# Block-diagonal gates as 64-channel products in four quarters of the array

## The chip, the cores and the metric

One core of a Trainium2 chip runs one inference step of a small diffusion backbone: 512 latent tokens and 128 context tokens, width 1024, float32 throughout. The metric is device time in microseconds. Three timed runs of the kernel before gave 560.26, 560.46 and 561.13; the median is 560.46.

TensorE (PE) makes products and writes them to a product buffer, ScalarE (ACT) and VectorE (DVE) take them from there, GpSimd (POOL) does some elementwise work, and SyncE (SP) issues the transfers.

## The reference, cut to what matters

The change touches the recurrent half of the token mixer. A projection gives the recurrence input `xl` (512 channels) and others; `xl` goes through a four-tap convolution, and two gates per direction are made from it by weight blocks of 64 x 64 channels:

```python
h = rmsnorm(x, norm1_g) * (1.0 + scale1) + shift1
xl, yl, q, k, v, og, gdn = jnp.split(h @ w_in, IN_SPLITS, axis=-1)
xc = centred_conv(xl, conv_w, conv_b)                  # 512 channels
xb = xc.reshape(B, T, 8, 64)
lr = einsum('btnc,sncd->sbtnd', xb, lru_wr) + lru_br   # s = 0, 1: forward, backward
li = einsum('btnc,sncd->sbtnd', xb, lru_wi) + lru_bi
log_a = 8 * sigmoid(lr) * log_sigmoid(lam);  a = exp(log_a)
b = sqrt(1 - a * a) * sigmoid(li) * xc
h[t] = a[t] * h[t-1] + b[t]                            # scan, forward and backward
```

`q`, `k`, `v` and the decays from `gdn` feed a gated linear attention; then come an output projection and a mixture of 16 experts. The modulation vectors (`shift`, `scale`, `gate`) are products of a conditioning vector with a large matrix, made in twelve parts.

## The kernel before

All 640 tokens are kept with channels on the 128 partitions, so 512 channels are four tiles `ch` = 0 to 3 of 128 channels. `hT` (in the profile `r`) holds the normed input, eight tiles of 128. One projection of 128 output channels (`project`, L1267) is eight steps, each a 128 x 128 weight times 512 and then 128 columns (`wide`, L1209). Its name is the product's: `xl0` to `xl3`, `k0`, `k1`, `q0`, `q1`; `gd` is the projection for the decays, `g0` to `g3` the decays themselves, `v0` to `v4` the values by token tile.

The gates of tile `ch` and direction `s` are `lr{ch}{s}0` and `lr{ch}{s}1`. Two blocks of 64 channels lie in one 128 x 128 weight in `lruw` with zeros in the other two quarters, and each gate is one `wide` product over `xc[:, ch]` (`gates`, L1275).

Every engine runs a list of its own, written by hand, and waits on semaphores. Products go through a ring of three buffers of `ps` (`ring`, `place`, `start` at L1189): a product waits until the one three places ahead of it in the list has been taken. `order` says in which order products are made and by whom they are taken ("A" ScalarE, "D" VectorE); the counts in `made` and `took` come from it. The modulation parts `ad{j}` are taken by ScalarE and turned on PE (`aT{j}`), and the turned ones are taken by VectorE (`take_mod`, L1718).

PE's order around the change: `xl0`, `xl1`, `xl2`; gates of tile 0; `xl3`; gates of tile 1; `ad4`, `ad5`; `gd`; `k0`; `g0` to `g3`; `aT4`, `aT5`; `k1`; gates of tiles 2 and 3; `q0`, `q1`; `ad6`, `ad7`; `v0`; `aT6`, `aT7`; `v1`; `ad8`, `ad9`; `v2` and so on.

VectorE's order: convolutions of tiles 0, 1, 2; gate input of tile 0; convolution of tile 3 (which needs `xl3`); gate input of tile 1; its half of adding the shift to `hT` (L1797; ScalarE does the other half); recurrence of tiles 0 and 1 (`recur`, L1831); `aT4`, `aT5`; the decays' sums; gate inputs of tiles 2 and 3; recurrence of tiles 2 and 3; two `differences` (L1891) for the attention; `aT6`, `aT7`. `gd` needs the shifted `hT`.

ScalarE takes gates with a tanh (`take_gates`, L967), then makes the decays of two tiles (`decays`, L974, which waits for the last gate) and the roots (`input_scales`), and copies the `q` and `k` products.

SP's queue: the gate weights are loaded into `lruw` at L577. Weight parts `a4` and `a5` (2 MB each) come next, and then the `qk` weights as four tiles of 512 KB (`load_tile`, L559), of which tile 0 waits for `adx`, tile 1 for `xl1`, tile 2 for `xl2` and tile 3 for `xl3`, since they go where the `xl` weights lie.

Of the kernel before, what the change touches and what calls it, by code (L numbers as in the profile page):

```python
# [12 lines left out]
P = 128  # L13
# [7 lines left out]
def hybrid_step(nc, x_prompt, x_sample, state_lru, state_gla, c, c_ctx, ada_w, ada_b, norm1_g, w_in,  # L21
# [4 lines left out]
    NS = x_sample.shape[1]  # L26
# [38 lines left out]
    with ctx:  # L65
# [36 lines left out]

        bcum = tmp[:, 12 * N:16 * N].rearrange("p (g n) -> p g n", g=4)
# [210 lines left out]

        def gates_order(ch):
            return [(f"lr{ch}{s}{w}", "A") for s in range(2) for w in range(2)]

        def adaln(*js):  # L320
            return [(f"ad{j}", "A") for j in js]

        def turned(*js):
            return [(f"aT{j}", "D") for j in js]

        order += gates_order(0) + [("xl3", "A")] + gates_order(1)
        order += adaln(4, 5) + [("gd", "A"), ("k0", "A")]
        order += [(f"g{g}", "A") for g in range(4)] + turned(4, 5) + [("k1", "A")] + gates_order(2) + gates_order(3)
        order += [("q0", "A"), ("q1", "A")] + adaln(6, 7)
        order += [("v0", "A")] + turned(6, 7) + [("v1", "A")] + adaln(8, 9)  # L330
# [14 lines left out]
        for t in range(NT - 1):  # L345
            ring += [f"mx{t + 1}", f"hh{t}"]
        ring += [f"hh{NT - 1}"]
        place = {name: n for n, name in enumerate(ring)}

# [47 lines left out]
        gdw_in = sem("gdw_in")  # L397
        lruw_in = sem("lruw_in")
        piece_in = [sem(f"piece_in{i}") for i in range(3)]
        tile_in = [sem(f"tile_in{i}") for i in range(4)]  # L400
# [64 lines left out]
        lfin_ready = sem("lfin_ready")  # L465
        lfinT = sem("lfinT")
        lfin_t_out = sem("lfin_t_out")
        outs = sem("outs")
# [81 lines left out]
        def _(sp):  # L550
# [82 lines left out]
            sp.dma_start(fing, final_g.rearrange("(a n) -> a n", a=1).to_broadcast([P, D])).then_inc(fg_in, 16)  # L633
            sp.wait_ge(lfin_t_out, 1)
            sp.dma_start(state_lru_new[0, 0].rearrange("s (c n) -> (s c) n", n=P), lfin_t[:, :]).then_inc(outs, 16)
# [226 lines left out]
        def _(act):  # L862
# [103 lines left out]

            def take_gates(ch):  # L967
                for s in range(2):
                    for w, dst in enumerate((tau, ix)):
                        b = 8 * w + 4 * s + ch  # L970
                        A(dst[:, 2 * (ch % 2) + s, :], ready(f"lr{ch}{s}{w}")[:, 0:N], ACT.Tanh, bias=hb[:, b:b + 1], scale=0.5) \  # L971
                            .then_inc(took["A"], 1)

            def decays(h):  # L974
                act.wait_ge(took["A"], count(f"lr{2 * h + 1}11")[1])
                for j in range(4):
                    if h == 0 and j == 2:
                        A(gd[:, :], ready("gd")[:, 0:N], ACT.Copy).then_inc(took["A"], 1)
                    m = 4 * (j % 2) + 2 * h + j // 2
                    A(av[:, j, :], tau[:, j, :], ACT.Exp, bias=lam[:, 3, m:m + 1], scale=lam[:, 3, m:m + 1])  # L980
                    chain(A(tau[:, j, :], tau[:, j, :], ACT.Tanh, bias=lam[:, 4, m:m + 1], scale=lam[:, 4, m:m + 1]))
# [57 lines left out]
            act.wait_ge(lam_ready, 1)  # L1039
            take_gates(0)  # L1040
            take_xl(3)
            take_gates(1)
            shift_rows()
# [142 lines left out]
        def _(pe):  # L1186
            mm = nc.tensor.matmul

            def start(name):  # L1189

                if name in turned_keys:
                    wait_taken(pe, f"kT{int(name[2:]) - 1}" if name != "kT0" else "aTx")
                    return product(name)
                if name in turned_heads:
                    t = int(name[2:])
                    if t >= 2:
                        wait_taken(pe, f"oT{t - 2}")
                    return product(name)
                if name in aside:
                    same = [m for m in aside if aside[m] == aside[name]]  # L1200
                    if same.index(name):
                        wait_taken(pe, same[same.index(name) - 1])
                    return product(name)
                n = place[name]
                if n >= RING:
                    wait_taken(pe, ring[n - RING])
                return product(name)
# [111 lines left out]
            pe.wait_ge(lruw_in, 16 * 8)  # L1319
            gates(0, 0)  # L1320
            gates(0, 1)
            project("xl3", weights("xl"), 3 * P)
            gates(1, 0)
            gates(1, 1)
            two_of(modulation, 4)
# [18 lines left out]

            for ch in (2, 3):
                gates(ch, 0)
                gates(ch, 1)
            wait_tile(pe, "qk", 0)
            project("q0", weights("qk"), 0)
            wait_tile(pe, "qk", 1)  # L1350
            project("q1", weights("qk"), P)
            two_of(modulation, 6)
# [13 lines left out]
            for g in range(4):  # L1366
# [23 lines left out]
                if g == 3:  # L1390
                    pe.wait_ge(mod_out, 3)
                    nc.tensor.transpose(ms[0:8 * KD, 0, 0:P], A2[:, :, :].rearrange("p a k -> p (a k)"), ident[:, :]).then_inc(rowsT, 1)
                    pe.wait_ge(lfin_ready, 8)
                    nc.tensor.transpose(ms[0:8, 0, P:2 * P], lfin[:, :], ident[:, :]).then_inc(lfinT, 1)
                for name, chunks in ((f"kvA{g}", range(SC)), (f"kvB{g}", range(SC, NC))):
# [21 lines left out]
            pe.wait_ge(att_ready, HEADS)  # L1417
            pe.wait_ge(rows_t_out, 1)
            pe.wait_ge(lfin_t_out, 1)

# [264 lines left out]
        def _(dve):  # L1685
# [275 lines left out]
            for g in range(4):  # L1961
# [5 lines left out]
                if g == 3:  # L1967
                    dve.wait_ge(rowsT, 1)
                    dve.wait_ge(lfinT, 1)
                    V.tensor_copy(rows_t[:, :], ms[0:8 * KD, 0, 0:P]).then_inc(rows_t_out, 1)  # L1970
                    V.tensor_copy(lfin_t[:, :], ms[0:8, 0, P:2 * P]).then_inc(lfin_t_out, 1)
                carry(g)
# [500 lines left out]
```

## Time and profile before

| | us |
|---|---|
| median of three runs | 560.46 |
| span of the profiled execution | 558.1 |
| PE busy | 520.2 (93%) |
| DVE busy | 288.1 (52%) |
| ACT busy | 193.5 (35%) |
| POOL busy | 87.7 (16%) |

The profile is of one execution. Its span runs from the first to the last instruction; the timed runs include what lies around it. A busy time adds up an engine's instructions, and PE's matmuls overlap by their filling and draining, so the distance from the start of one group to the start of the next tells their cost better than the sum of their durations. A float32 product appears as two records. In a row of PE, `64*128` is the part of the array that is used (rows * columns), and `64x128` the moving operand. The engine behind `<-` in brackets is the one whose work ended an idle time.

### The profile page before, as it was taken

Reading aid. Unit: us, or ns where it says so; the run is one execution under the profiler, and the core shown is the slowest. Engines: PE = TensorE matmul, PEld = TensorE weight load, DVE = VectorE, ACT = ScalarE, POOL = GpSimd, SP = SyncE. Lnnn points to the kernel's source line nnn. Section 1 sums busy time; section 2 is a strip of 40 time slices with the busy share of each in tenths; the row PEclk is TensorE's granted clock in tenths of the full one; section 3 lists DMA queues with packets and bytes.
Section 4 is the critical chain, followed back from the end, with each engine's and each line's share of the span. In section 5 each row is a group of like instructions: output and inputs, shape, how many; then the busy total and the mean of one; then the engine's idle time right before and its main releaser. Section 6 shows DMA issues by size and latency. Waiting matters only on the chain.

```text
span 558.1 us, 7642 instructions
## 1 busy us (share of the span) xinstructions
PE 520.2 (93%) x2924; PEld 262.6 (47%) x2924; DVE 288.1 (52%) x629; ACT 193.5 (35%) x357; POOL 87.7 (16%) x100
## 2 busy tenths in 40 slices
PE   3899999999999999999999999987999999999980
PEld 2445545554443666555645555553534454333320
DVE  4521754949520393411153654557556656656661
ACT  6322279993321231243432211221000154334450
POOL 4000000000430211000000000004022255442423
PEclk9999999999999999999999999988999999999995
DMA  8997646104680960440004492469989999999521
GB/s 321 387 289 225 203 138 239 38 1 136 241 301 1 287 222 2 129 158 0 1 1 145 135 400 111 152 239 305 394 309 370 410 411 412 401 381 389 195 90 70
DMA packets 62327, 120.52 MB, mean 216 GB/s; under 512 B 11649, under 2 KB 29394, under 8 KB 60626
## 3 DMA queue, kind: packets, MB, share of 16 engines
q1 hardware_dynamic: 54088, 104.23, 52.6%
q0 software_dynamic: 8064, 15.75, 7.7%
q8 instruction: 24, 0.39, 0.3%
q14 instruction: 13, 0.11, 0.1%
q10 hardware_dynamic: 138, 0.04, 0.0%
HBM read 112.36 MB, written 21.27 MB: 239 GB/s over the span
## 4 chain that ended last, share of the span: by engine, by line
PE 58%; DVE 3%; DMA 2%; ACT 1%; issue 1%; POOL 0%; SPq 0%; POOLq 0%; ACTq 0%; DVEq 0%
PE ps L1499 12%; PE ms L1599 12%; PE ps L1212 11%; PE ps L1633 5%; PE ms L1595 5%; PE ps L1629 2%; PE ps L1572 2%; PE ms L1472 1%; PE ps L1613 1%; DMA sg<-in_state_gla_dram 1%; PE ps L1439 1%; DMA mixT<-h_rows,slot_tok 1%; PE ps L1429 1%; PE ps L1382 1%; PE ps L1463 1%
## 5 line engine op out<-in xcount | busy, mean ns | idle before, releaser
L1212 PE MATMUL ps<-r,wring 128*128 128x512 f32 (+1 forms) x512 | 143.5, 436 | 1.5 <-ACT mixT L998 0.9
L1212 PEld LDWEIGHTS ps<-r,wring 128*128 128x128 f32 x512 | 78.9, 191 | 67.3 <-issue 66.9
L1499 PE MATMUL ps<-wring,mixT 128*128 128x512 f32 x160 | 72.3, 598 | 0.3 <-DVE mixT L1996 0.3
L1599 PE MATMUL ms<-wring,tmp 128*32 128x512 f32 x288 | 66.3, 599 | 0.0
L772 POOL DMA_INDIRECT mixT<-h_rows,slot_tok x13 | 17.2, 1322 | 181.2 <-DVE slot_tok L2158 170.8
L1499 PEld LDWEIGHTS ps<-wring,mixT 128*128 128x128 f32 x160 | 29.2, 190 | 31.2 <-issue 31.2
L1286 PE MATMUL ps<-wring,r 128*128 128x512 f32 x80 | 35.6, 598 | 0.5 <-issue 0.5
L1144 ACT ACTIVATE tmp<-ms 128x256 f32<-128x256 f32 x13 | 5.0, 383 | 77.6 <-PE ms L1599 48.9
L1117 ACT ACTIVATE gd<-xres 128x512 f32<-128x512 f32 x10 | 6.3, 630 | 56.7 <-DVE xres L2035 56.7
L1286 PEld LDWEIGHTS ps<-wring,r 128*128 128x128 f32 x80 | 14.8, 190 | 19.9 <-issue 19.8
L1155 ACT ACTIVATE tmp<-xres 128x512 f32<-128x512 f32 x20 | 12.6, 630 | 33.2 <-DVE xres L2345 33.2
L2341 DVE TENSOR_TENSOR tmp<-ps,tmp 128x512 f32<-128x512 f32 x24 | 16.6, 692 | 13.4 <-PE ps L1633 8.8
L1599 PE MATMUL ms<-r,tmp 128*32 128x512 f32 x144 | 22.9, 624 | 0.2 <-DVE tmp L2212 0.2
L1599 PEld LDWEIGHTS ms<-wring,tmp 128*32 128x32 f32 x288 | 15.9, 110 | 12.5 <-issue 12.1
L1599 PE MATMUL ms<-tmp 128*32 128x512 f32 x144 | 21.7, 594 | 0.0
L1996 DVE TENSOR_TENSOR mixT<-mixT,gd 128x640 f32<-128x640 f32 x4 | 3.3, 826 | 34.5 <-ACT gd L1091 34.5
L1212 PE MATMUL ps<-tmp 128*128 128x512 f32 (+1 forms) x64 | 18.1, 436 | 0.6 <-ACT tmp L971 0.5
L1633 PE MATMUL ps<-mixT,gd 128*32 128x512 f32 x72 | 18.1, 594 | 0.0
L1633 PE MATMUL ps<-wring,gd 128*32 128x512 f32 x96 | 18.1, 592 | 0.0
L790 POOL DMA_INDIRECT residual_rows<-xres,back_row x10 | 9.9, 988 | 51.3 <-DVE xres L2345 51.0
L1572 PE MATMUL ps<-ident,mixT 128*128 128x128 f32 x104 | 15.0, 287 | 2.7 <-DMA mixT<-h_rows,slot_tok 2.7
L2345 DVE TENSOR_TENSOR xres<-xres,tmp 128x512 f32<-128x512 f32 x24 | 16.6, 692 | 0.8
(380 smaller groups left out, 845.5 us busy)
## 6 DMA issues: line engine op xcount, KB each, us to landing
wring<-in_ada_w_dram SPq DMA_DIRECT2D x12, 2048.0 KB, 10.9
wring<-in_exp_w_dram SPq DMA_DIRECT2D x7, 2048.0 KB, 12.6
wring<-in_w_in_dram SPq DMA_DIRECT2D x16, 512.0 KB, 4.8
r<-in_exp_w_dram SPq DMA_DIRECT2D x4, 2048.0 KB, 13.1
wring<-in_exp_w_dram SPq DMA_DIRECT2D x8, 1024.0 KB, 7.0
tmp<-in_exp_w_dram SPq DMA_DIRECT2D x4, 2048.0 KB, 15.3
wring<-in_w_out_dram SPq DMA_DIRECT2D x2, 2048.0 KB, 12.2
vtok<-in_exp_w_dram SPq DMA_DIRECT2D x4, 1024.0 KB, 11.3
```

Source lines behind the costliest of these rows:

```text
L772: pool.indirect_dma_start(gx[:, b, :], None, h2_d[:, :], rows_at(slot_tok[:, e:e + 1]), bounds_check=N - 1, oob_is_err=False).then_inc(gx_ ...
L1155: A(sq[:, cols], xr[:, u % 3, cols], ACT.Square, accum_out=un[:, h, u:u + 1]).then_inc(z_sum, 1)
L1212: i = mm(d, lhsT, r, start=first, stop=last)
L1286: i = mm(dst[:, 0:512], hT[:, k, t * P:(t + 1) * P], w[:, k, :], start=(k == 0), stop=(k == KD - 1))
L1499: i = mm(product(f"mx{t}")[:, half * 512:(half + 1) * 512], mixT[:, k, t * P:(t + 1) * P], w[:, k, :], start=(k == 0), stop=(k == KD - 1))
L1572: i = nc.tensor.transpose(ps[:, 0, k * P:(k + 1) * P], step_of(gx[:, u % 3, :], k), ident[:, :])
L1595: i = mm(ms[:, b, :], xgT[:, b, k, :], e13[load_slot[own]][:, k, :], start=(k == 0), stop=(k == KD - 1))
L1599: i = mm(ms[r:r + 32, b, :], xgT[:, b, k, r:r + 32], w[:, k, :], start=(k == 0), stop=(k == KD - 1), skip_group_check=True)
L1629: i = mm(ps[:, 2, cols], aT[:, b, k, :], e2_steps[load2_slot[own]][k][:, cols], start=(k == 0), stop=(k == DC - 1))
L1633: i = mm(ps[r:r + 32, 2, cols], aT[:, b, k, r:r + 32], w[:, cols], start=(k == 0), stop=(k == DC - 1), skip_group_check=True)
L2341: tt_(g, ps[:, 2, cols], g, ALU.mult).then_inc(y_taken, 1)
L2345: tt_(xr[:, u % 3, cols], xr[:, u % 3, cols], g, ALU.add).then_inc(z_half, 1)
```

## The change

Each gate is made as two products of 64 x 64, one for each half of the tile, and the two gates of a direction together use the four quarters of the array: the first gate the quarters on the diagonal, the second the other two. For that the second gate's weights lie in exchanged partition halves, and it reads a copy of the convolved tile in which the two halves of 64 partitions are exchanged (`xswap`). The copy is made by two transfers per tile on SP's queue, after the third of the four `qk` tiles (tile 3 of the channels after the fourth). It goes to memory that is free at that time: the convolution inputs of tiles 0 and 1, and the `q` tiles.

The order changes with it. Between the pairs of gates stand parts of a projection: `xl3` by two steps ahead of each of the first four pairs, `q0` and `q1` by four steps between the last ones. A projection that is not finished keeps its place in the ring (`hold`). ScalarE takes `lr10*` ahead of `xl3` and `q0` ahead of tile 3's gates, and copies `q1` in the midst of the second decays.

Apart from this, two semaphores for the transposed final states are merged into others.

```diff
+        xswap = [xlp[:, 0, 0:N], xlp[:, 1, 0:N], q[:, 0, :], q[:, 1, :]]
...
-        order += gates_order(0) + [("xl3", "A")] + gates_order(1)
+        order += gates_order(0) + gates_order(1, [0]) + [("xl3", "A")] + gates_order(1, [1])
...
+        def hold(name, firsts):
+
+            ring.remove(name)
+            ring.insert(ring.index(firsts[0]), name)
+            for first in firsts[1:]:
+                ring.insert(ring.index(first), f"held:{name}")
...
-                        sp.dma_start(lruw[half * LB:(half + 1) * LB, wn, s, :, half * LB:(half + 1) * LB],
+                        at_rows = half if wn == 0 else 1 - half
+                        sp.dma_start(lruw[at_rows * LB:(at_rows + 1) * LB, wn, s, :, half * LB:(half + 1) * LB],
...
-            for i in range(4):
+            def swap_halves(ch):
+
+                sp.wait_ge(conv_ready, ch + 1)
+                if ch >= 2:
+                    sp.wait_ge(swapped[ch % 2], 32)
+                for half in range(2):
+                    sp.dma_start(xswap[ch][half * LB:(half + 1) * LB, :], xc[(1 - half) * LB:(2 - half) * LB, ch, :]) \
+                        .then_inc(swapped[ch % 2], 16)
+
+            for i in range(3):
                 load_tile("qk", i)
+            for ch in range(3):
+                swap_halves(ch)
+            load_tile("qk", 3)
+            swap_halves(3)
...
+                    if h == 1 and j == 2:
+                        take_q(1)
...
             take_gates(2)
+            take_q(0)
             take_gates(3)
             decays(1)
             input_scales()
-            take_q(0)
-            take_q(1)
...
-                for w in range(2):
-                    wide(start(f"lr{ch}{s}{w}"), lruw[:, w, s, ch, :], xc[:, ch, :], True, True).then_inc(product_ready, 1)
+                pe.wait_ge(swapped[ch % 2], 32 * (ch // 2 + 1))
+                dsts = [start(f"lr{ch}{s}{w}") for w in range(2)]
+                srcs = [xc[:, ch, :], xswap[ch]]
+                for cols in (slice(0, NS), slice(NS, N)):
+                    for w in range(2):
+                        for half in range(2):
+                            outs_at = slice(half * LB, (half + 1) * LB)
+                            rows_at = outs_at if w == 0 else slice((1 - half) * LB, (2 - half) * LB)
+                            i = mm(dsts[w][outs_at, cols], lruw[rows_at, w, s, ch, outs_at], srcs[w][rows_at, cols],
+                                   start=True, stop=True, skip_group_check=True)
+                        if cols.stop == N:
+                            i.then_inc(product_ready, 1)
```

How it stands on PE behind `xl2`, before (`tmp` holds `xc` and `lruw`; `r` is `hT`; all products of `xl2` are above):

```order
L1212 MATMUL ps<-tmp 128x512 [waits act_took,conv_ready,lruw_in]
L1212 MATMUL ps<-tmp 128x128
L1212 MATMUL ps<-tmp 128x512 [waits act_took]
L1212 MATMUL ps<-tmp 128x128
L1212 MATMUL ps<-tmp 128x512 [waits act_took,conv_ready]
```

and in the changed kernel:

```order
L1240 MATMUL ps<-r,wring 128x512 [waits act_took,lruw_in]
L1240 MATMUL ps<-r,wring 128x128
L1240 MATMUL ps<-r,wring 128x512
L1240 MATMUL ps<-r,wring 128x128
L1314 MATMUL ps<-tmp 64x512 [waits act_took,swapped0,conv_ready]
L1314 MATMUL ps<-tmp 64x512 x3
L1314 MATMUL ps<-tmp 64x128 x4
L1240 MATMUL ps<-r,wring 128x512 [waits act_took]
```

The gates have moved behind two steps of `xl3`, and the first of them now also waits for the copy (`swapped0`).

On PE behind `k1`, before (eight such pairs of rows, and then `q0`):

```order
L1212 MATMUL ps<-tmp 128x512 [waits dve_took,conv_ready]
L1212 MATMUL ps<-tmp 128x128
L1212 MATMUL ps<-tmp 128x512 [waits dve_took]
...
L1212 MATMUL ps<-tmp 128x512 [waits act_took]
L1212 MATMUL ps<-tmp 128x128
L1212 MATMUL ps<-r,wring 128x512 [waits act_took,tile_in0]
```

and in the changed kernel (the copies of tiles 2 and 3 are in `qk`):

```order
L1314 MATMUL ps<-tmp 64x512 [waits dve_took,swapped0,conv_ready]
L1314 MATMUL ps<-tmp 64x512
L1314 MATMUL ps<-qk,tmp 64x512 x2
L1314 MATMUL ps<-tmp 64x128 x2
L1314 MATMUL ps<-qk,tmp 64x128 x2
L1240 MATMUL ps<-r,wring 128x512 [waits act_took,tile_in0]
...
L1314 MATMUL ps<-tmp 64x512 [waits act_took,swapped0,conv_ready]
...
L1240 MATMUL ps<-r,wring 128x512 [waits act_took]
```

All of `q0` and the first half of `q1` now stand ahead of the last pair of gates; before, they stood behind it.

On SP's queue, before, from the weight parts `a4` and `a5`:

```order
L588 DMA rw<-in_router_ew_dram 128x8x16
L557 DMA wring<-in_ada_w_dram 128x8x512 [waits product_ready] x2
L563 DMA wring<-in_w_in_dram 128x8x128 [waits product_ready] x4
L557 DMA wring<-in_ada_w_dram 128x8x512 [waits product_ready] x2
L563 DMA wring<-in_w_in_dram 128x8x128 [waits product_ready] x4
```

and in the changed kernel (`tmp<-tmp` are the copies of tiles 0 and 1, `qk<-tmp` those of 2 and 3):

```order
L569 DMA wring<-in_ada_w_dram 128x8x512 [waits product_ready] x2
L575 DMA wring<-in_w_in_dram 128x8x128 [waits product_ready] x3
L610 DMA tmp<-tmp 64x640 [waits conv_ready]
L610 DMA tmp<-tmp 64x640
L610 DMA qk<-tmp 64x640 [waits swapped0,conv_ready]
L610 DMA qk<-tmp 64x640
L575 DMA wring<-in_w_in_dram 128x8x128 [waits product_ready]
L610 DMA qk<-tmp 64x640 [waits swapped1,conv_ready]
L610 DMA qk<-tmp 64x640
L569 DMA wring<-in_ada_w_dram 128x8x512 [waits product_ready] x2
```

The copies stand between the third and the fourth `qk` tile, those of tile 3 behind the fourth.

## Rows read from the trace of the kernel before

**Rows 1.** The page: busy time of PE; its granted clock in 40 slices
```profile
PE 520.2 (93%) x2924; PEld 262.6 (47%) x2924; DVE 288.1 (52%) x629; ACT 193.5 (35%) x357; POOL 87.7 (16%) x100
...
PEclk9999999999999999999999999988999999999995
```

**Rows 2.** PE in order of time (start us, us, instruction xcount [idle before]), 59 to 140
```profile
59.02 4.49 PE L1212 MATMUL ps<-tmp 128*128 128x512 f32 x16
63.35 8.82 PE L1212 MATMUL ps<-r,wring 128*128 128x512 f32 x32
72.00 4.49 PE L1212 MATMUL ps<-tmp 128*128 128x512 f32 x16
76.42 3.64 PE L1229 MATMUL ps<-wring,cs 128*32 128x512 f32 x32
81.04 2.40 PE L1332 MATMUL ps<-r,wgd 128*32 128x512 f32 x32 [0.98 <-issue]
...
106.53 3.48 PE L1212 MATMUL ps<-tmp 128*128 128x512 f32 x12
110.55 5.67 PE L1212 MATMUL ps<-tmp 128*128 128x512 f32 x20 [0.53 <-ACT tmp L971]
...
133.46 3.64 PE L1229 MATMUL ps<-wring,cs 128*32 128x512 f32 x32
```

**Rows 3.** PE in order of time, half a projection and 64x64 products
```profile
197.85 4.59 PE L1212 MATMUL ps<-r,wring 128*128 128x512 f32 x16
202.38 1.32 PE L1403 MATMUL ps<-vtok,tmp 64*64 64x128 f32 x40
203.63 0.70 PE L1212 MATMUL ps<-r,wring 128*128 128x512 f32 x1
```

**Rows 4.** Line L563, second and third `qk` tile: issue (ns, start us), landing
```profile
L563 SPq DMA_DIRECT2D wring<-in_w_in_dram x1: 2415/2415/2415, 54.9 to 54.9; - x1
...
DMA to landing us min/median/max: 9.6/9.6/9.6
...
L563 SPq DMA_DIRECT2D wring<-in_w_in_dram x1: 1628/1628/1628, 59.2 to 59.2; - x1
...
DMA to landing us min/median/max: 6.8/6.8/6.8
```

**Rows 5.** Line L577, the eight loads of gate weights to 64 partitions
```profile
DMA to landing us min/median/max: 5.0/6.1/7.9
```

**Rows 6.** DVE in order of time, convolution to shift, and second recurrence
```profile
73.18 0.63 DVE L1816 TENSOR_SCALAR tmp<-tmp,smT 128x664 f32<-128x664 f32 x1 [6.67 <-ACT tmp L950]
...
80.31 0.29 DVE L1801 TENSOR_SCALAR r<-r,mod 128x128 f32<-128x128 f32 x1
...
125.77 0.82 DVE L1836 SCALAR_TENSOR_TENSOR tmp<-tmp 128x640 f32<-128x640 f32 x1 [7.38 <-ACT tmp L986]
...
143.24 0.82 DVE L1902 TENSOR_TENSOR tmp<-tmp 128x640 f32<-128x640 f32 x1
145.19 0.19 DVE L1722 TENSOR_REDUCE mod<-ps 128x8 f32<-128x32 f32 x1 [1.13 <-PE ps L1236]
```

**Rows 7.** ACT in order of time, `k1` to the second decays
```profile
107.71 0.68 ACT L989 ACTIVATE qk<-ps 128x640 f32<-128x640 f32 x1
...
116.26 0.79 ACT L971 ACTIVATE tmp<-ps,hb 128x640 f32<-128x640 f32 x1 [0.29 <-PE ps L1212]
117.09 0.92 ACT L980 ACTIVATE tmp<-tmp,lam 128x640 f32<-128x640 f32 x1
```

**Rows 8.** PE in order of time, modulation parts 8 and 9
```profile
152.47 3.64 PE L1229 MATMUL ps<-wring,cs 128*32 128x512 f32 x32
```

**Rows 9.** PE in order of time, an idle in the last third
```profile
384.09 1.42 PE L1572 MATMUL ps<-ident,mixT 128*128 128x128 f32 x8 [2.74 <-DMA mixT<-h_rows,slot_tok]
```

**Rows 10.** Windows behind it: us, busy times, then PE's granted clock, DMA share, GB/s
```profile
385.00:386.00 1.00, 0.82 (x7) 0.33 (x10) 0.96 (x3) 0.45 (x1) 0.89 (x1) 0.50 0.82 295
...
388.00:389.00 1.00, 1.00 (x12) 0.31 (x8) 0.88 (x4) 0.00 (x0) 0.96 (x1) 0.81 0.85 283
```

More of the change, by code:

```diff
@@ L315, in hybrid_step, with gates_order @@
         modulations = [2, 3, 0, 1, "x"] + list(range(4, 12))
-        def gates_order(ch):
-            return [(f"lr{ch}{s}{w}", "A") for s in range(2) for w in range(2)]
+        def gates_order(ch, ss=range(2)):
+            return [(f"lr{ch}{s}{w}", "A") for s in ss for w in range(2)]
         def adaln(*js):
@@ L324, in turned @@
             return [(f"aT{j}", "D") for j in js]
-        order += gates_order(0) + [("xl3", "A")] + gates_order(1)
+        order += gates_order(0) + gates_order(1, [0]) + [("xl3", "A")] + gates_order(1, [1])
         order += adaln(4, 5) + [("gd", "A"), ("k0", "A")]
-        order += [(f"g{g}", "A") for g in range(4)] + turned(4, 5) + [("k1", "A")] + gates_order(2) + gates_order(3)
-        order += [("q0", "A"), ("q1", "A")] + adaln(6, 7)
+        order += [(f"g{g}", "A") for g in range(4)] + turned(4, 5) + [("k1", "A")] + gates_order(2)
+        order += [("q0", "A")] + gates_order(3) + [("q1", "A")] + adaln(6, 7)
         order += [("v0", "A")] + turned(6, 7) + [("v1", "A")] + adaln(8, 9)
@@ L347, in hybrid_step @@
         ring += [f"hh{NT - 1}"]
+        def hold(name, firsts):
[3 more added lines that the diff above has]
+                ring.insert(ring.index(first), f"held:{name}")
+        hold("xl3", ["lr000", "lr010", "lr100", "lr110"])
+        hold("q0", ["lr210", "lr300"])
+        hold("q1", ["lr310", "ad6"])
         place = {name: n for n, name in enumerate(ring)}
@@ L398, in hybrid_step @@
         lruw_in = sem("lruw_in")
+        swapped = [sem(f"swapped{i}") for i in range(2)]
         piece_in = [sem(f"piece_in{i}") for i in range(3)]
@@ L465, in hybrid_step @@
         lfin_ready = sem("lfin_ready")
-        lfinT = sem("lfinT")
-        lfin_t_out = sem("lfin_t_out")
         outs = sem("outs")
@@ L633, in _ @@
             sp.dma_start(fing, final_g.rearrange("(a n) -> a n", a=1).to_broadcast([P, D])).then_inc(fg_in, 16)
-            sp.wait_ge(lfin_t_out, 1)
+            sp.wait_ge(rows_t_out, 2)
             sp.dma_start(state_lru_new[0, 0].rearrange("s (c n) -> (s c) n", n=P), lfin_t[:, :]).then_inc(outs, 16)
@@ L965, in shift_rows, with take_gates @@
                 i.then_inc(hT_ready, 1)
-            def take_gates(ch):
-                for s in range(2):
+            def take_gates(ch, ss=range(2)):
+                for s in ss:
                     for w, dst in enumerate((tau, ix)):
@@ L1040, in _ @@
             take_gates(0)
+            take_gates(1, [0])
             take_xl(3)
-            take_gates(1)
+            take_gates(1, [1])
             shift_rows()
@@ L1205, in start @@
                 if n >= RING:
-                    wait_taken(pe, ring[n - RING])
+                    wait_taken(pe, ring[n - RING].split(":")[-1])
                 return product(name)
@@ L1319, in _ @@
             pe.wait_ge(lruw_in, 16 * 8)
[L1320 to L1324, printed above, removed]
+            for n, (ch, s) in enumerate(((0, 0), (0, 1), (1, 0), (1, 1))):
+                project("xl3", weights("xl"), 3 * P, range(2 * n, 2 * n + 2))
+                gates(ch, s)
             two_of(modulation, 4)
@@ L1343, in _ @@
             project("k1", weights("qk"), QK + P)
-            for ch in (2, 3):
-                gates(ch, 0)
-                gates(ch, 1)
+            gates(2, 0)
             wait_tile(pe, "qk", 0)
-            project("q0", weights("qk"), 0)
+            project("q0", weights("qk"), 0, range(0, 4))
+            gates(2, 1)
+            project("q0", weights("qk"), 0, range(4, KD))
+            gates(3, 0)
             wait_tile(pe, "qk", 1)
-            project("q1", weights("qk"), P)
+            project("q1", weights("qk"), P, range(0, 4))
+            gates(3, 1)
+            project("q1", weights("qk"), P, range(4, KD))
             two_of(modulation, 6)
@@ L1393, in _ @@
                     pe.wait_ge(lfin_ready, 8)
-                    nc.tensor.transpose(ms[0:8, 0, P:2 * P], lfin[:, :], ident[:, :]).then_inc(lfinT, 1)
+                    nc.tensor.transpose(ms[0:8, 0, P:2 * P], lfin[:, :], ident[:, :]).then_inc(rowsT, 1)
                 for name, chunks in ((f"kvA{g}", range(SC)), (f"kvB{g}", range(SC, NC))):
@@ L1417, in _ @@
             pe.wait_ge(att_ready, HEADS)
-            pe.wait_ge(rows_t_out, 1)
-            pe.wait_ge(lfin_t_out, 1)
+            pe.wait_ge(rows_t_out, 2)
             def attend(t):
@@ L1967, in _ @@
                 if g == 3:
-                    dve.wait_ge(rowsT, 1)
-                    dve.wait_ge(lfinT, 1)
+                    dve.wait_ge(rowsT, 2)
                     V.tensor_copy(rows_t[:, :], ms[0:8 * KD, 0, 0:P]).then_inc(rows_t_out, 1)
-                    V.tensor_copy(lfin_t[:, :], ms[0:8, 0, P:2 * P]).then_inc(lfin_t_out, 1)
+                    V.tensor_copy(lfin_t[:, :], ms[0:8, 0, P:2 * P]).then_inc(rows_t_out, 1)
                 carry(g)
```

## Prediction

> **What bounds the kernel now.** I read first the page's busy times: TensorE (PE) is busy for 93% of the span at a granted clock of nine tenths or more in 37 of 40 slices [rows 1]. The reader is to see that PE sets the pace, so what matters is when PE can go on. Next I read PE in order of time over the stretch that the change touches [rows 2]: four stretches of gates and projections follow each other with two gaps, 0.98 us ahead of the gate projection gd at 81.04 and half a microsecond inside the gates of channels 2 and 3. Any wait that the change adds there is therefore paid in full unless PE work is moved over it. Last I read who feeds PE there: the transfers of SP's queue [rows 4, 5], VectorE [rows 6] and ScalarE [rows 7].
>
> **The change, part by part.**
>
> *The gates' own time.* Four gates of 640 columns take PE from 59.02 to 63.35 and again from 72.00 to 76.42 [rows 2]: 8.75 us for four pairs, 2.19 a pair. A pair in quarters is 2 gates x 2 halves x 640 = 2,560 moving columns of 64x64 tiles. The trace has just that amount: 20 such products of 128 columns (two records each) stand at 202.38 and the next work starts at 203.63, so 1.25 us. The projection ahead of it, also 2,560 columns but on the whole array, took 4.53 [rows 3]. So four quarters do run side by side. Half a projection inside an undisturbed one costs 8.65 / 2 = 4.33 (63.35 to 72.00), and 4.53 between small tiles: 0.20 for the two switches. A pair with its switches is 1.45, 0.74 less than now, 5.9 us over eight pairs. A projection step costs 8.65 / 8 = 1.08. All of this is PE time; whether it reaches the end depends on the waits below.
>
> The reservation is that in the row every other product goes to the other half of the product buffer, as the two row halves of the array do; in the change the two halves of one gate come from different row halves and go to one buffer. No row shows that, and it is a rival below. The Trainium skill, "TensorEngine Tiling (Array Packing)", section "Restrictions and Gotchas", says that different row tiles cannot access the same PSUM bank at once. By that rule the two halves of each gate would run one after the other; by the row they would not.
>
> *First wait: the copy with exchanged halves.* It is made by two transfers per channel on SP's queue, behind the third of four weight tiles. Before, that tile was issued at 59.2 and its issue took 1.63, so the copies of channel 0 cannot be issued before 60.8. The second tile, issued at 54.9, landed after 9.6 at 64.5; the third after 6.8 at 66.0 [rows 4]: they land one after the other, 512 KB in 1.5 us. A copy of 128 x 640 x 4 bytes = 328 KB behind them lands 1.0 later, at 67.0. The nearest transfers of 64 partitions landed 5.0 to 7.9 after issue [rows 5], which gives 65.8 to 68.7. I take 67.0. PE, done with xl2 at 59.02, has only two steps of xl3 to do (2.16) and stands at 61.2: it waits 5.8 (4.6 to 7.5). Behind the waiting product the other six steps of xl3 are queued, and behind those VectorE.
>
> *Second wait: the shift.* xl3 now ends after three pairs and six steps: 67.0 + 3 x 1.45 + 6 x 1.08 = 77.8, where it was 72.00: 5.8 later. VectorE then convolves channel 3, scales its input and adds the shift: 73.18 to 80.60 before, 8.6 behind xl3's end [rows 6], and nothing of that is changed; so 86.4. gd waits for it and goes from 81.04 to about 86.4: **5.4 later** (4.2 to 7.1). PE is ready at 77.8 + 1.45 + 3.64 for two modulations = 82.9 and waits 3.5. The saving of the first four pairs is thus all lost here: it lies in front of a chain that starts at xl3's end. The modulations that covered that chain still stand there, but the gates that helped to cover it are now ahead of xl3's last steps.
>
> *Third wait: the second recurrence.* From gd to the end of k1 PE's order is unchanged, so I count from that end (106.53 before). ScalarE takes k1 from 107.71 for 0.68, 1.9 behind it [rows 7]; q0 needs that buffer. Then: four steps of q0 (4.33) to 6.2, a pair 7.7, q0's rest 12.0, a pair 13.5, half of q1 17.8, the last pair 19.3, the rest of q1 23.6. PE reached the modulations at 133.46, 26.9 behind: 3.3 gained. But the last gate was taken at 116.26 in 0.79 and the decays started at 117.09, 10.6 behind k1; now the last pair ends at 19.3, and two takings of about 0.8 bring the decays to 21.0, plus as much as k1's copy, 0.68, for q1's, which now stands between the decays [rows 7]: 11.1 later. The decays, roots and VectorE's recurrence are unchanged (start 125.77, the differences behind it end at 144.06 [rows 6]): now 37.5 + 11.1 = 48.6 behind k1. Only then does VectorE take the turned modulation aT6, whose buffer modulation 8 needs. Before, VectorE stood waiting for aT6 and took it at 145.19 in 0.19 [rows 6]; modulation 8 started at 152.47, 45.9 behind k1 [rows 8]. Now it can start at 48.6 + 0.2 + 0.1 = 48.9, although PE is there at 45.9 - 3.3 = 42.6: PE waits 6.3, and the net is **3.0 later**. The bounds are 2 and 4 (1 us for the takings and the copy). The slack of about 7 us that VectorE had there is less than the 11.1 that the interleaving costs it.
>
> *The clock.* PE now idles 5.8, 3.5 and 6.3 us. In the trace one idle of 2.74 ended at 384.09 [rows 9]; from 385.0 the granted clock was 0.50, that is 1.2 GHz in place of 2.4, until 388.4 (0.50 in three windows from 385 on and 0.81 in the fourth [rows 10]). Half of 3.4 is 1.7 us lost. Three such are 5.1; without any, 0. In two of the three the idle goes on for longer than the 3.6 from its start to the fall, so part of the low stretch passes unused. I take 4.0.
>
> *At no cost.* Two semaphores become one at the transposed final states; the weights of the second gate land in exchanged rows by the same eight transfers; the copies of channels 1 to 3 land several pairs ahead of their use. The later issue of the fourth tile and of modulations 6 and 7 is hidden by the 25 us of gd, k0 and the decay products; without that cover each would cost its wait.
>
> *The sum.* 5.4 + 3.0 + 4.0 = 12.4 on a span of 558.1 is 570.5. The profiled execution's span is 2.4 below the median of the timed runs, 560.46, which lies around the span; so I add it: **572.9 us**. Ends: 4.2 + 2 + 0 = 6.2, so 566.7, and 7.1 + 4 + 5.1 = 16.2, so 576.7. PE's account agrees: waits of 15.6 in place of 1.5 (0.98 + 0.53), less 5.9 of gates, is 8.2 against 5.4 + 3.0 before the clock.
>
> **The rivals.**
>
> *Two quarters at a time.* The two halves of a gate go to one buffer from two row halves, and one waits for the other, which leaves two running: a pair is 2 x 1.25 + 0.20 = 2.70, not less than the 2.19 now. xl3 ends 3 x 1.25 = 3.75 later, and so does gd; the last pair ends 4 x 1.25 = 5.0 later behind k1. That gives 12.4 + 8.75 = 21.2: 581.6. If only half the overlap is lost, 577. For it: no row has this pattern. Against: the outputs lie in different partitions. Four one after the other (a pair near 4.7) would give about 597.
>
> *The waits are shorter than they look.* If the copies pass the tiles and land by 65.8, and no clock falls, it is the low end, 566.7. The third wait stands even if the copies land at once. That is in the forecast's own range.
>
> *The lag is given back after the values.* This is the other side: if from 182 on the end is set by transfers that do not start from PE's products, a lag of 12 us at modulation 8 would be hidden, and the time would be that of before, 560.5, or less. The point from which it decides is a slack of 12 us behind the values. For it: the DMA engines are nearly full in the last third. Against: PE is nearly full there too [rows 1], and the loads behind the values are released by the last value product, the expert loads by the routing, so they move with PE. Partly, it would give 563 to 568.
>
> *The gates are the bound that they seem.* If both feeding chains kept their old times, 5.9 us would come off: 554.5. Against: the chain behind xl3 alone takes 8.6 us and starts later.
>
> **How the numbers follow.** Forecast 0.72, with its own range 566.5 to 577. Two at a time or worse 0.13 (577 to 597). Given back, fully 0.04 or partly 0.06. Gates as bound 0.05. I widen the range downwards for the partly hidden lag and upwards for half the overlap lost: 563 to 580. What a measurement can tell from no change is 0.2%, about 1.1 us: faster 0.05, same 0.04, slower 0.91.
>
> **What would show it.** In the profile of the changed kernel: PE idle ahead of the first 64-row product until about 67, released by the copy; a pair in about 1.25; xl3's end near 78 to 79; a second idle ahead of gd, released by VectorE; the first decay of the second recurrence 21 behind k1's end; a third idle of some 6 us ahead of modulation 8, released by VectorE's reduction of aT6; granted clock near 0.5 behind some of these. I am wrong if the first copy lands by 62, if PE does not stop ahead of modulation 8, or if the distance between PE's products at 182 and the end shrinks by several microseconds.

## The result and the profile after

The changed kernel takes 574.72 us (median of 4 runs, 574.31 to 576.16) where the kernel before takes 560.36 beside it: a ratio of 1.0255, 95% interval 1.0237 to 1.0272, so 14.4 us slower. The forecast was 572.9. The profiled execution has a span of 573.3, 15.2 longer than before.

The page of the changed kernel, beside [rows 1]: busy time, and PE's granted clock.

```profile
PE 520.5 (91%) x2988; PEld 260.4 (45%) x2988; DVE 288.5 (50%) x629; ACT 192.8 (34%) x357; POOL 87.0 (15%) x100
PEclk9999798999979999999999999997999999999996
```

PE is busy for as long as before, although the gates are shorter. So PE's new time is idle time, and the clock row says why the busy time did not fall: slices 5, 7 and 12 have dropped to 7, 8 and 7, all at 9 before. Three waits of PE (us in total, times, longest) name the idle time. (The longest wait of all, 7.8 for VectorE's L1749, is no part of it: it is 7.7 in the kernel before.)

```profile
PE ps L1314 <- issue: 7.2, 1, 7.2
PE ps L1257 <- DVE mod L1760: 5.9, 1, 5.9
PE ps L1368 <- issue: 3.7, 1, 3.7
```

L1314 is the gates' product, L1368 is gd, L1257 a modulation. "issue" stands where the profile shows no releaser; what ended these two waits is read below, from what PE waits for. In order of time on PE (start us, us, instruction, idle before it), to be laid beside [rows 2] and [rows 8]:

```profile
68.16 2.41 PE L1314 MATMUL ps<-tmp 64*64 64x512 f32 x16 [7.24 <-issue]
70.50 4.22 PE L1240 MATMUL ps<-r,wring 128*128 128x512 f32 x8
74.65 1.31 PE L1314 MATMUL ps<-tmp 64*64 64x512 f32 x16
75.89 2.43 PE L1240 MATMUL ps<-r,wring 128*128 128x512 f32 x8
...
81.84 1.31 PE L1314 MATMUL ps<-tmp 64*64 64x512 f32 x16
83.08 3.64 PE L1257 MATMUL ps<-wring,cs 128*32 128x512 f32 x32
90.44 3.83 PE L1368 MATMUL ps<-r,wgd 128*32 128x512 f32 x32 [3.72 <-issue]
...
117.44 0.65 PE L1314 MATMUL ps<-tmp 64*64 64x512 f32 x2
117.45 0.65 PE L1314 MATMUL ps<-qk,tmp 64*64 64x512 f32 x2
117.92 0.60 PE L1314 MATMUL ps<-tmp 64*64 64x512 f32 x2
117.93 0.60 PE L1314 MATMUL ps<-qk,tmp 64*64 64x512 f32 x2
...
166.13 5.40 PE L1257 MATMUL ps<-wring,cs 128*32 128x512 f32 x32 [5.89 <-DVE mod L1760]
171.46 4.99 PE L1324 MATMUL ps<-wring,r 128*128 128x512 f32 x11
```

A pair takes 1.24 us (74.65 to 75.89). The four rows from 117.44 show why: the halves of the first gate (moving from `tmp`) and of the second (from the copy, `qk`) start within 0.01 us of each other; each row holds both halves of its gate (`x2`). The value product at 171.46 started at 156.04 before:

```profile
156.04 4.13 PE L1286 MATMUL ps<-wring,r 128*128 128x512 f32 x9
```

That is 15.4 later, and the span is 15.2 longer. So the whole loss lies ahead of this row, and nothing is given back behind it.

PE's granted clock (the figure behind the five busy times) in four windows:

```profile
64.00:68.00 4.00, 0.00 (x0) 0.00 (x0) 0.60 (x2) 0.00 (x0) 0.00 (x0) 0.50 0.78 185
68.00:74.00 6.00, 5.84 (x22) 2.83 (x23) 0.82 (x1) 1.48 (x2) 0.00 (x0) 0.50 0.23 58
...
92.00:94.00 2.00, 2.00 (x19) 0.76 (x13) 0.00 (x0) 0.48 (x1) 0.00 (x0) 0.50 1.06 409
...
163.00:169.00 6.00, 2.87 (x16) 0.79 (x20) 4.92 (x8) 4.46 (x8) 4.47 (x3) 0.50 0.01 3
```

Behind each of the three waits PE works at 1.2 GHz for a while. The pair at 68.16 takes 2.34 and not 1.24, the two steps behind it 4.15 and not 2.35: 2.9 us. From gd's start to k1's end it is 27.0 and not 25.5: 1.5. The two modulations at 166.13 take 5.33 and not 3.57: 1.8. Together 6.2.

The rows that feed PE, first VectorE from the convolution of channel 3 to the end of the shift, and the end of the differences with the reduction of aT6 (beside [rows 6]); then ScalarE at the last pair (beside [rows 7]); then the issue of the first copy on SP's queue, with its way to landing.

```profile
82.93 0.62 DVE L1854 TENSOR_SCALAR tmp<-tmp,smT 128x664 f32<-128x664 f32 x1 [4.61 <-ACT tmp L976]
...
90.06 0.28 DVE L1839 TENSOR_SCALAR r<-r,mod 128x128 f32<-128x128 f32 x1
...
165.16 0.82 DVE L1940 TENSOR_TENSOR tmp<-tmp 128x640 f32<-128x640 f32 x1
165.90 0.28 DVE L1760 TENSOR_REDUCE mod<-ps 128x8 f32<-128x32 f32 x2
```

```profile
136.91 1.48 ACT L997 ACTIVATE tmp<-ps,hb 128x640 f32<-128x640 f32 x2 [4.28 <-PE ps L1314]
138.43 0.92 ACT L1008 ACTIVATE tmp<-tmp,lam 128x640 f32<-128x640 f32 x1
```

```profile
L610 SPq DMA_DIRECT2D tmp<-tmp x1: 1716/1716/1716, 60.8 to 60.8; - x1
DMA to landing us min/median/max: 5.3/5.3/5.3
...
L610 SPq DMA_DIRECT2D tmp<-tmp x3: 594/597/597, 62.5 to 63.8; - x3
DMA to landing us min/median/max: 4.1/5.1/5.6
```

The first half of the copy takes 1.7 us to issue, so the second half goes out at 62.5 and lands 5.6 later, at 68.1; PE's first pair starts at 68.16. VectorE's part of the shift ends at 90.34, ScalarE's at 88.27; gd starts at 90.44.

### The profile page after: what moved, and what is told of

Same layout as the page of the kernel before. It is cut to its first block, busy times and chain, and to the rows that moved or that the text cites. A ratio compares the mean times of both kernels' runs of the same rounds, so it can differ in the third digit from the quotient of the medians.

```text
span 573.3 us, 7788 instructions
## 1 busy us (share of the span) xinstructions
PE 520.5 (91%) x2988; PEld 260.4 (45%) x2988; DVE 288.5 (50%) x629; ACT 192.8 (34%) x357; POOL 87.0 (15%) x100
## 4 chain that ended last, share of the span: by engine, by line
PE 56%; DMA 3%; DVE 3%; ACT 1%; issue 1%; POOL 0%; POOLq 0%; SPq 0%; ACTq 0%; DVEq 0%
PE ps L1240 12%; PE ps L1537 12%; PE ms L1637 10%; PE ms L1633 5%; PE ps L1671 4%; DMA wring<-in_exp_w_dram 3%; PE ps L1667 2%; PE ps L1610 2%; PE ps L1586 1%; PE ms L1510 1%; PE ps L1651 1%; PE ps L1477 1%; PE ps L1467 1%; PE ps L1421 1%; PE ps L1501 1%
## 5 line engine op out<-in xcount | busy, mean ns | idle before, releaser
L1240 PE MATMUL ps<-r,wring 128*128 128x512 f32 (+1 forms) x512 | 146.9, 442 | 2.3 <-ACT mixT L1026 0.9
L1240 PEld LDWEIGHTS ps<-r,wring 128*128 128x128 f32 x512 | 80.3, 193 | 70.6 <-issue 70.2
L1637 PE MATMUL ms<-wring,tmp 128*32 128x512 f32 x288 | 65.0, 594 | 0.0
L1637 PE MATMUL ms<-r,tmp 128*32 128x512 f32 x144 | 21.6, 594 | 1.4 <-DMA wring<-in_exp_w_dram 1.0
L1257 PE MATMUL ps<-wring,cs 128*32 128x512 f32 x128 | 16.3, 656 | 5.9 <-DVE mod L1760 5.9
L1637 PEld LDWEIGHTS ms<-wring,tmp 128*32 128x32 f32 x288 | 15.6, 110 | 12.5 <-issue 12.1
L997 ACT ACTIVATE tmp<-ps,hb 128x640 f32<-128x640 f32 x16 | 11.8, 791 | 25.2 <-PE ps L1314 25.2
L1314 PE MATMUL ps<-tmp 64*64 64x512 f32 (+1 forms) x96 | 11.5, 493 | 7.2 <-issue 7.2
```

Of the source, the lines that this page charges most:

```text
L1240: i = mm(d, lhsT, r, start=first, stop=last)
L1257: i = mm(dst[r:r + 32, 0:512], vec[:, k, :], w[:, k, :], start=(k < 4), stop=(k >= 4), skip_group_check=True)
L1314: i = mm(dsts[w][outs_at, cols], lruw[rows_at, w, s, ch, outs_at], srcs[w][rows_at, cols], start=True, stop=True, skip_group_check=True)
L1637: i = mm(ms[r:r + 32, b, :], xgT[:, b, k, r:r + 32], w[:, k, :], start=(k == 0), stop=(k == KD - 1), skip_group_check=True)
```

## The experiments

The theory is that of the prediction: three waits (copy, shift behind xl3, decays behind the last pair) and their clock. Each run is compared with runs of the kernel before on its own chip (560.3 to 560.8).

### Another queue for the copies

```
-            for ch in range(3):
-                swap_halves(ch)
+            swap_halves(2)
...
+            for ch in range(2):
+                act.wait_ge(conv_ready, ch + 1)
+                for half in range(2):
+                    act.dma_start(xswap[ch][...], xc[..., ch, :]).then_inc(swapped[ch % 2], 16)
             take_gates(0)
```

> The changed kernel with one edit: the exchanged copies of tiles 0 and 1 are issued from ScalarE's queue (behind its taking of xl2, near 60) and not from SP's behind three weight tiles. Theory (the first wait is the copy standing in SP's queue): the copy lands at 62.5 to 64 in place of 68.1, PE's first wait shrinks from 7.2 us to 2 to 3, with it most of the low clock behind it (2.8), and xl3's end, the shift and gd come 7 to 9 us earlier; the waits ahead of gd (3.7) and ahead of modulation 8 (5.9) stay. Time 566 to 568. Rival (the transfer engines are full until 67 whatever the queue): landing near 68 and 574 to 575.

Measured: 572.88, ratio 1.0227 (1.0196 to 1.0258). The queue of ScalarE, then PE:

```profile
59.84 0.52 ACTq L1070 DMA_DIRECT2D tmp<-tmp  x1
...
60.72 2.34 ACTq L1070 DMA_DIRECT2D tmp<-tmp  x3
```

```profile
67.33 2.41 PE L1318 MATMUL ps<-tmp 64*64 64x512 f32 x16 [5.43 <-issue]
```

The second half of the copy, for which PE waits, goes out 1.8 earlier (60.72 for 62.5), and the pair starts 0.8 earlier. This execution was already 1.0 behind when ScalarE took xl2 (59.78 for 58.79), so the wait itself says more: 5.4 in place of 7.2, where two other runs with the same first half and SP's queue (the old order of the second half, and q0 spread, both below) have 7.0 and 7.6. My expectation of 2 to 3 missed: the place in SP's queue is some 2 us of the wait and not the most of it. From 59 to 64 the changed kernel moves 297 GB/s, and the kernel before, without copies, 299. Copies on a queue of their own need 4.9 to 7.7 us to land there, while those of channels 2 and 3, which go out with the transfer engines nearly free, need 2.5 to 2.6. This points to the weight tiles' bytes, which are in the way whichever queue the copy stands in; no run without the tiles tests it.

### The second half in the old order

The changed kernel with the four pairs of channels 2 and 3 together again, q0 and q1 behind them:

```
+            for ch in (2, 3):
+                gates(ch, 0)
+                gates(ch, 1)
...
+            project("q0", weights("qk"), 0)
...
+            project("q1", weights("qk"), P)
```

> The changed kernel, with the second half in the old order: the gates of tiles 2 and 3 directly behind each other (still in quarters, still with the copy), then q0 and q1. Theory (the third wait is the recurrence made late by the projections between the gates): the decays start 11 to 12 us behind k1's end in place of 21.0, the wait ahead of modulation 8 is gone and the clock does not fall there; PE loses up to 3.6 us since the gates now wait for ScalarE to empty the three buffers. Time 570 to 571.5. Rival (the third wait comes from elsewhere, for instance the lag of the first half): it stays and PE's loss adds to it, 575 to 578.

Measured: 575.35, ratio 1.0261 (1.0216 to 1.0306): a miss, in the range of the rival, though not by its cause. PE's waits, one window, and PE in order of time:

```profile
PE ps L1311 <- ACT tmp L995: 4.8, 3, 2.9
```

```profile
125.00:128.00 3.00, 2.34 (x16) 0.78 (x16) 2.40 (x3) 1.10 (x2) 0.00 (x0) 0.50 0.00 0
```

```profile
130.64 19.45 PE L1237 MATMUL ps<-r,wring 128*128 128x512 f32 x64
...
168.88 3.64 PE L1254 MATMUL ps<-wring,cs 128*32 128x512 f32 x32
```

The third wait is gone (nothing stands in brackets at 168.88), so its cause is confirmed. But a pair needs two of the three product buffers at once, and so waits until ScalarE has emptied one of the pair ahead. With these waits the clock falls to 0.50, and four pairs last from 117.3 to 130.6: 13.3 us, where they would be 5.0. So the decays start 14.9 behind k1 and not the 11 to 12 that I wrote. The interleaving in the change avoids these waits between pairs and brings the third wait in their place.

### The order alone

The changed kernel's order with the old whole-array gates, no copies:

```
-                dsts = [start(f"lr{ch}{s}{w}") for w in range(2)]
...
+                for w in range(2):
+                    wide(start(f"lr{ch}{s}{w}"), lruw[:, w, s, ch, :], xc[:, ch, :], True, True).then_inc(product_ready, 1)
```

> The changed kernel's order of gates and projections with the gates of before: one whole-array product per gate, no copy, no exchanged weights. Theory (order and copy each cost): no first wait; the shift still hangs on xl3's end, PE waits 2 to 3 us ahead of gd; the third wait stays at about 6 us, the last gates taken some 24 us behind k1; time 568 to 571, that is most of the loss without any quarter product. Rival (the copy alone is the loss): 560 to 562.

Measured: 568.76, ratio 1.0152 (1.0116 to 1.0188). The theory holds: of the 14.4 lost, 8.2 come without any quarter or copy. gd starts 1.7 later than before, and modulation 8 waits 5.58 for VectorE, with the clock low behind it:

```profile
158.80 5.56 PE L1253 MATMUL ps<-wring,cs 128*32 128x512 f32 x32 [5.58 <-DVE mod L1746]
```

### PE kept busy in the three waits

Products whose results nobody reads fill the waits (8, 4 and 6 of 512 columns):

```
+            def keep_busy(n, src):
+                for _ in range(n):
+                    mm(ms[:, 0, :], ident[:, :], src, start=True, stop=True, skip_group_check=True)
...
+                    keep_busy(8, xc[:, 0, 0:512])
                 gates(ch, s)
```

> The changed kernel with PE given products whose results nobody reads, in its three waits: 8, 4 and 6 products of 512 columns (about 0.85 us each) ahead of the first gates, ahead of gd and ahead of modulation 8. They fill the waits nearly and no more. Theory (the clock that falls in the waits costs 2.8, 1.5 and 1.8 us): the granted clock stays at 1.00 from 59 to 175, the waits end when they did, and the time is 568 to 569. Rival (the waits alone are the loss and the slower products behind them are hidden): 574 to 575.

Measured: 569.75, ratio 1.0164 (1.0141 to 1.0187), span 566.8.

```profile
PEclk9999999999999999999999999997999999999996
```

```profile
161.80 3.64 PE L1257 MATMUL ps<-wring,cs 128*32 128x512 f32 x32 [0.80 <-DVE mod L1770]
```

The three fallen slices are back at nine. The waits themselves stay, filled with work for nothing; 5.0 us are gained at the median and 6.5 at the span. The median is 0.75 above the range that I wrote. What is left against before, 9.2 at the median and 8.7 at the span, is the three waits without the clock.

### The quarters alone

Quarters and copies, both halves in the old order (the edit of the second half is shown above; in the first, xl3 stands whole between the pairs of channel 0 and those of channel 1):

```
+            gates(0, 0)
+            gates(0, 1)
+            project("xl3", weights("xl"), 3 * P)
+            gates(1, 0)
+            gates(1, 1)
```

> Quarters and copies kept, both halves back in the order of the kernel before (pairs together, xl3 between the two tiles, q0 and q1 behind the last pair). Theory (the copies' landing and the serial hand-over of pairs to ScalarE cost as much as the order does): TensorE reaches the first pair at 59.0 and waits 9 us for the copy, which lands at 68; xl3 ends near 83, gd starts near 92; in the second half pairs wait for ScalarE as in e2_late_old_order; 574 to 578. Rival (the new order is the whole loss, the copy hides when nothing is moved around it): first wait under 4 us, 560 to 566.

Measured: 577.43, ratio 1.0302 (1.0276 to 1.0327), as the theory has it. Nothing covers the copy, and the second pair waits for ScalarE:

```profile
69.36 2.41 PE L1309 MATMUL ps<-tmp 64*64 64x512 f32 x16 [9.21 <-issue]
72.79 2.41 PE L1309 MATMUL ps<-tmp 64*64 64x512 f32 x16 [1.02 <-ACT tmp L994]
```

gd starts at 93.4 (I wrote 92). So neither part is good by itself: the order without the quarters loses 8.2, the quarters without it 17.

### Two other orders, one for each half

In the second half, q0 in four pieces behind the four pairs, so that the last pair comes early but ScalarE has time between pairs:

```
+            for n, (ch, s) in enumerate(((2, 0), (2, 1), (3, 0), (3, 1))):
+                gates(ch, s)
...
+                project("q0", weights("qk"), 0, range(2 * n, 2 * n + 2))
...
+            project("q1", weights("qk"), P)
```

> The changed kernel, but in the second half two depth steps of q0 stand behind each of the four pairs and all of q1 behind them. Theory (the third wait comes from the decays starting 21.0 us behind k1): the last pair ends 4 x 1.24 + 3 x 2.18 = 11.5 behind k1, the decays start near 13.5 behind it, modulation 8 starts 41 to 43 behind k1 (48.7 in the changed kernel) without a wait or low clock behind it, and all that follows goes earlier with it: 6 to 7.5 us off, 567 to 569. Rival (behind the values another chain sets the time, so a gain there is lost): 572 to 575.

Measured: 568.92, ratio 1.0139 (1.0114 to 1.0164), 5.8 off the changed kernel.

```profile
118.30 0.65 PE L1313 MATMUL ps<-tmp 64*64 64x512 f32 x2
...
161.63 3.64 PE L1256 MATMUL ps<-wring,cs 128*32 128x512 f32 x32
```

Modulation 8 starts 43.3 behind k1, without a wait (just past the upper end of what I wrote: PE waits 0.8 and 0.4 for ScalarE between the pairs).

In the first half, xl3 whole ahead of the pairs, and the shift all on VectorE at once behind it:

```
+            project("xl3", weights("xl"), 3 * P)
+            for ch in range(2):
+                gates(ch, 0)
+                gates(ch, 1)
...
-                for k in range(1, KD, 2):
+                for k in range(KD):
```

> The changed kernel, but xl3 stands whole ahead of the four pairs, covering the copy's way, and VectorE makes the whole shift of hT before it goes on. Theory: xl3 ends near 68, the first pair waits under 1 us for the copy, the pairs hand over to ScalarE at some 2 us each and end near 75, gd starts near 78 to 79 without a wait (90.4 in the changed kernel, 81.0 before); nothing later takes it back: 13 us off the changed kernel with the clock kept, 560 to 563. Rival (recurrence of the first half, later on VectorE, now sets gd's successors): gd early, but a new wait before k1 or behind it; 566 to 572.

Measured: 563.42, ratio 1.0045 (1.0028 to 1.0062), 11.3 off the changed kernel, a little less than I wrote: gd starts at 80.39, not 78 to 79, as three of the pairs wait 0.96 each for a buffer. This run changes two things, the place of xl3 and the engine and place of the shift; what each is worth by itself no run here shows. The third wait is still there, with its low clock.

```profile
80.39 2.39 PE L1366 MATMUL ps<-r,wgd 128*32 128x512 f32 x32
...
154.47 6.59 PE L1254 MATMUL ps<-wring,cs 128*32 128x512 f32 x32 [5.62 <-DVE mod L1758]
```

Both together:

> e7 and e6 together. Theory (two waits and their clock, each by itself): gains add, modulation 8 starts 41 to 43 us behind k1, 552 to 556. Rival (the two are one chain and the second gives nothing once the first is gone): 560 to 563.

Measured: 556.13, ratio 0.9923 (0.9907 to 0.994): faster than the kernel before by 0.8%. The gains add: 5.8 and 11.3 by themselves, 18.6 together.

```profile
81.10 2.39 PE L1365 MATMUL ps<-r,wgd 128*32 128x512 f32 x32
...
149.79 3.64 PE L1253 MATMUL ps<-wring,cs 128*32 128x512 f32 x32
```

gd stands where it stood before (81.04), so the first half is just even; modulation 8 is 2.7 earlier than in [rows 8]. That is the gain of the profiled executions, whose spans are 555.6 and 558.1.

### What the quarters earn in that order, and the last waits

The last kernel with whole-array gates and no copies, as the order alone was made above:

> e8_both, but the gates are whole-array products of 128 x 128 blocks as in the kernel before, and there are no copies: what is left is the order alone. Theory (in e8_both the quarters earn the second half, the order the rest): first half gd starts near 80 to 81 (e8_both 81.1; no wait for a copy, but four pairs of 2.19 instead of 1.24 with hand-over waits between); second half TensorE has 3.8 us more to do, modulation 8 starts 45.5 to 47.5 behind k1 (43.3 in e8_both), 557.5 to 560. Rival (the order alone earns it, the quarters nothing): 555 to 557.

Measured: 557.76, ratio 0.9953 (0.9925 to 0.998).

```profile
68.72 8.82 PE L1232 MATMUL ps<-tmp 128*128 128x512 f32 x32
...
151.63 3.64 PE L1249 MATMUL ps<-wring,cs 128*32 128x512 f32 x32
```

By the ratios the better order alone (with the shift on VectorE) earns 2.6 of the 4.3 us, as the theory had it. In the traces the quarters bring modulation 8 forward by 1.8 (151.63 to 149.79). Of the 3.8 less of PE's work that I counted, 0.9 goes to two waits for ScalarE that the pairs in quarters have there and whole-array pairs have not, and some 0.6 to the switches (2.35 for two steps between pairs, 2.16 here). In the first half the four whole-array pairs stand in 8.82 without a gap, and the quarters earn nothing. The 1.8 rests on one trace of each kernel. The timed intervals overlap, and the fastest runs of the two are alike (556.0 and 556.1), so that the quarters earn anything in the whole time is not shown.

Then the last waits: modulations 4 and 5 between the first three pairs, where ScalarE empties the buffers.

```
+            gates(0, 0)
+            modulation(4)
+            gates(0, 1)
+            modulation(5)
+            gates(1, 0)
+            gates(1, 1)
```

> e8_both, but modulations 4 and 5 stand between the first three pairs, so that ScalarE's emptying of a pair lies beside them. Theory (each of the three waits of 0.96 between the pairs of the first half is a hand-over, since a pair needs two of the three product buffers): two of the three waits go, gd starts 1.5 to 2 us earlier (79.2 to 79.6), all behind it with it: 554 to 555. Rival (the modulations' weights have not landed by 71, or ScalarE's larger share between the pairs delays the decays): 556 to 558.

Measured: 553.82, ratio 0.9877 (0.9856 to 0.9898), the fastest of all, a little under the 554 to 555 that I wrote.

```profile
68.66 1.31 PE L1311 MATMUL ps<-tmp 64*64 64x512 f32 x16 [0.58 <-issue]
69.89 1.92 PE L1254 MATMUL ps<-wring,cs 128*32 128x512 f32 x16
...
78.36 2.40 PE L1368 MATMUL ps<-r,wgd 128*32 128x512 f32 x32
...
147.51 3.64 PE L1254 MATMUL ps<-wring,cs 128*32 128x512 f32 x32
```

gd is 2.7 earlier than in the run of both orders: 0.9 because the copy was there sooner in this execution, 1.9 for the two waits that are gone. This order with whole-array gates was not run, so what the quarters are worth in it is open.

## Why the prediction was right, and where its steps missed

*A pair of gates* was put at 1.25, 1.45 with switches. It takes 1.24, and a pair with two projection steps 3.59 (74.65 to 78.24, the next pair), where 1.45 + 2.16 = 3.61 was counted. The rival of two quarters at a time falls: the halves of one gate do run together into one buffer. The Trainium skill, "TensorEngine Tiling (Array Packing)", section "Restrictions and Gotchas", would have different row tiles keep out of one PSUM bank at the same time; by that a pair would be 2.5. The trace has 1.24 for just that pattern, and the measurement decides.

*The first wait* was put at 5.8 with the copy landing at 67.0. It was 7.2, with the landing at 68.1, within the bounds (65.8 to 68.7). The step that failed is the landing behind the weight tile: I let both halves go out at 60.8 and land 1.0 behind a tile that was in at 66.0. The first half alone took 1.7 to issue and landed at 66.1; the tile was in only at 67.2; and the second half landed at 68.1, behind the first half of channel 1's copy (67.3). How much of the 1.1 is the issue, and how much the bytes of channel 1's copy, which I had left out, no run separates.

*The second wait* was put at 3.5 and was 3.7. The chain behind xl3's end took 8.5 (81.84 to 90.34) where 8.6 was counted. gd came 9.4 later and not 5.4, and the difference is in two other terms: 1.2 of the copy's landing and 2.9 of the clock.

*The third wait* came as it was worked out: the decays start 138.43 - 117.44 = 21.0 behind k1, modulation 8 starts 48.7 behind it (48.9 forecast), PE waits 5.9 (6.3 forecast), net 2.75 later (3.0 forecast). Spreading q0 and the old order both take the wait away.

*The clock* is the term that was mis-sized: 4.0 taken, bounded by 5.1, and 6.2 measured, outside its own bounds. I gave each wait the 3.4 us of low clock that had followed the one idle of 2.74 in the trace of before [rows 9, 10], and let part of them pass while PE idles. Windows of one us show the clock low for longer in two of the three: from about 63.9 to 74.2, 91.2 to 94.6 and 162.9 to 169.7, of which PE has work for 6.0, 3.4 and 3.6. What passed while PE idled (4.3, 0 and 3.2) did not leave less for the work behind, and the first wait cost 2.9 where 1.7 was the most that I allowed one. In time the kept-busy kernel gets back 5.0 at the median and 6.5 at the span.

*The sum*: 5.4 + 1.2 for gd, 2.75 for the third wait and 6.2 for the clock is 15.6, against 15.4 at the value product and 15.2 at the span. The time measured lies 1.8 above the forecast, in the forecast's own range. The rival that gives the lag back behind the values falls: 402.1 us lie between that product and the end before, 401.8 after, and 400.3 to 404.0 in the ten other runs, whatever their lag. The idle of [rows 9] is itself gone in the changed kernel, where PE comes to that product (399.40) from a stretch at 0.50; yet 173.9 us lie behind it, and 174.0 before. So between these two executions the low clock behind that idle, from which I took the price, leaves no difference at the end; that the three waits' low clock does cost time rests on the kept-busy kernel. The gates as bound, at 554.5, would have needed both chains at their old times; the best order found (553.8) comes to about that time in another way, by moving work and not by shorter gates alone.

What stays open: why the clock falls in the old order of the second half, at waits of 2.9, 1.0 and 1.0, and does not fall at three waits of 0.96 in the run of both orders.

## What to carry to other kernels

A product that gets shorter gains only if what it waits for and what waits for it keep their times: here the 0.95 us off each pair was worth less than a copy through full transfer engines and a recurrence that started 11 us later behind k1. Move the work that a chain hangs from (xl3 ahead of the shift, the last gates ahead of the recurrence) to the front, and put the work that nobody waits for between products whose buffers another engine has to empty. When a forecast adds idle time to PE, do not take the low clock behind a long wait from that behind a short one: here it lasted 10 us about a wait of 7.2, and 3.4 behind one of 2.74.

## What the runs showed of the hardware that was not expected

- Behind an idle of 7.2 us the granted clock was 0.50 from 64 to 74, 6 us into the work; behind one of 3.7 it fell only after PE had begun to work again at 90.44 (0.61 from 91 to 92, 0.50 from 92 to 94). Unread products in the idle kept it at nine tenths or more in every slice of these stretches.
- While the weight tiles were landing, a copy from SBUF to SBUF on a queue of its own took 4.9 to 7.7 us from issue to landing; on the tiles' queue it took 4.1 to 5.6. The later copies of channels 2 and 3, with the transfer engines nearly free, landed in 2.5 to 2.6.
- Two row halves of the array write one product buffer at the same time: a pair of gates in four quarters takes 1.24 us.
